# Expert stage of a two-layer trunk: gathered rows as high and low parts, another order around the router, eleven ring places

## The diff under test

- The transposed modulated rows are kept as `y_hi` (ACT copy to FP32R) and `y_lo` (DVE subtraction, four of 128x512); `sel` and `sel_s` become FP32R. Every gather is two FP32R products (high, low) for each one float32 product.
- On TensorE all four row transposes come before the wait for the router; the second gate crossing comes after the first gather; the first narrow gather moves from the last gate unit to the second up unit.
- On VectorE the split of the first gathered rows goes before the ranking of the experts (which ends in `order_ready` 2), and the low parts of units 2 and 3 behind it. The `place`/`now`/`full` copies move to GpSimd, which begins them at `order_ready` 3.
- On ScalarE the first gathered half is evacuated before the high part of unit 3.
- The ring has 11 places; the `fifth_raw` and `fifth_lo` places go, and the synchronizing engine's loop over pairs is unrolled.
- GpSimd's sums of modulation units reuse place 0 for the fifth sum.

```diff
-PAIR_RING = 12
+PAIR_RING = 11
+    POOL_PLACE = (0, 1, 2, 3, 0)
...
 # SyncE
-                elif r < PAIR_RING - 1:
+                elif r < PAIR_RING:
                     sp.wait_ge(split_used, S0)
-                elif r == PAIR_RING - 1:
-                    sp.wait_ge(crossed, len(CROSSINGS))
                 else:
                     sp.wait_ge(split_used, S0 + held_before[n] + 1)
...
-            with sp.Fori(1, PAIRS) as p:
...
+            for p in range(1, PAIRS):
+                wide, narrow = expert_at(p * 2, 1), expert_at(p * 2 + 1, 1)
+                for u in body[p]:
+                    q, who, kind, s, i = u
+                    sp.wait_ge(split_used, S0 + held_before[number[u]] + 1)
+                    load_pair_unit(number[u], kind, s, i, old if q < p else wide if who == "L" else narrow)
...
 # GpSimd
+            pool.wait_ge(order_ready, 3)
+            then(pool.tensor_copy(now[:, :], place[:, 0, 0:4]))
...
+            pool.tensor_copy(full_i[:, :], full[:, :]).then_inc(place_done, 1)
...
 # ScalarE
-                    act_e.activation(y[:, g, half * 512:(half + 1) * 512], bank[i][:, :], ACT.Copy).then_inc(ym_done, 1)
+                    act_e.activation(y_hi[:, g, half * 512:(half + 1) * 512], bank[i][:, :], ACT.Copy).then_inc(ym_done, 1)
...
+            evacuate_l(0, 0)
             pair_hi_of(3)
-            evacuate_l(0, 0)
             evacuate_l(0, 1)
...
 # VectorE
-            gate_half(4, 22, gate_f, 0, gate_f[:, 0:512], 4)
+            def modulated_low(j):
...
+                dve.tensor_tensor(y_lo[:, g, cs], bank[i][:, :], y_hi[:, g, cs].bitcast(F32), ALU.subtract).then_inc(ym_low, 1)
+            dve.wait_ge(pool_sums, 8 * len(POOL_SUMS))
+            modulated_low(0)
+            modulated_low(1)
             dve.wait_ge(pos_ready, 1)
...
             select(table[:, 0, :], sell_done)
+            modulated_low(2)
+            modulated_low(3)
+            gate_half(4, 22, gate_f, 0, gate_f[:, 0:512], 4)
+            split_l(0, 0)
+            split_l(0, 1)
...
             dve.tensor_copy(order_i[:, 1:E], rank).then_inc(order_ready, 1)
+            pair_lo_of(2)
+            pair_lo_of(3)
...
             gate_half(4, 23, gate_f, 1, gate_f[:, 512:1024], 4)
-            split_l(0, 0)
-            pair_lo_of(2)
-            split_l(0, 1)
-            pair_lo_of(3)
...
 # TensorE
-            for i in ROW_ORDER[0:3]:
+            for i in ROW_ORDER:
                 rows_of(i)
...
-                for k in range(4 * half, 4 * half + 4):
-                    for g in range(G):
-                        last = mm(bank[...], y[:, g, k * P:(k + 1) * P], sel[:, g, :], ...)
+                for rows in (y_hi, y_lo):
+                    if n == 0 and rows is y_lo:
+                        pe.wait_ge(ym_low, 2 * half + 2)
+                    for k in range(4 * half, 4 * half + 4):
+                        for g in range(G):
+                            last = mm(bank[...], rows[:, g, k * P:(k + 1) * P], sel[:, g, :], ...)
...
-            pe.wait_ge(ym_done, 2)
+            pe.wait_ge(ym_done, 4)
             gather_l(0, 0)
-            pe.wait_ge(ym_done, 4)
             gather_l(0, 1)
+            pe.wait_ge(gate_done, 7)
+            across(23, 4)
```

More of the change, by code:

```diff
@@ L258, in trunk_kernel @@
         taken[slot_of[n]].append(n)
-    assert len(number) == E * NU and BODY == 2 * NU and BODY % PAIR_RING == 0 and FIRST_BODY == BODY - 2
-    assert all(held_before[n] == n - PAIR_RING for n in range(FIRST_BODY, E * NU))
-    assert all(slot_of[n] == slot_of[n - BODY] for n in range(FIRST_BODY + BODY, E * NU))
+    assert len(number) == E * NU and BODY == 2 * NU and FIRST_BODY == BODY - 2
     def by_row_pairs(v):
@@ L295, in trunk_kernel @@
         fifth_hi = sb("fifth_hi", [P, UNIT], F32R)
[L296 to L299, removed]
+        y_lo = sb("y_lo", [P, G, D], F32R)
         x = sb("x", [P, G, D])
+        rows_high = ExitStack()
+        y_hi = sb("y_hi", [P, G, D], F32R, where=rows_high)
+        rows_high.close()
         y = sb("y", [P, G, D])
         mixed = ExitStack()
-        sel_s = sb("sel_s", [P, G, P], where=mixed)
+        sel_s = sb("sel_s", [P, G, P], F32R, where=mixed)
         sel_ts = sb("sel_ts", [P, T], F32R, where=mixed)
@@ L413, in trunk_kernel @@
         ye_lo = sb("ye_lo", [P, D], F32R, where=moe)
-        sel = sb("sel", [P, G, P], where=moe)
+        sel = sb("sel", [P, G, P], F32R, where=moe)
         sel_t = sb("sel_t", [P, T], F32R, where=moe)
@@ L483, in trunk_kernel @@
         sell_done = sem("sell_done"); sels_done = sem("sels_done"); now_done = sem("now_done")
-        ym_tp = sem("ym_tp"); ym_done = sem("ym_done")
+        ym_tp = sem("ym_tp"); ym_done = sem("ym_done"); ym_low = sem("ym_low")
         hgl_ready = sem("hgl_ready"); hgl_high = sem("hgl_high"); hgl_done = sem("hgl_done")
@@ L510, in trunk_kernel @@
         ring_raw = [raw[:, (N0 + i) % RAW, :] for i in range(RAW)] + [w_raw[:, i, :] for i in range(SPLIT)] + [
-            more_raw[:, :], fifth_raw[:, :]]
+            more_raw[:, :]]
         ring_low = [raw_low[:, (N0 + i) % RAW, :] for i in range(RAW)] + [w_lo[:, i, :] for i in range(SPLIT)] + [
-            more_lo[:, :], fifth_lo[:, :]]
+            more_lo[:, :]]
         ring_in = [unit_in[(N0 + i) % RAW] for i in range(RAW)] + more_in
@@ L618, in expert_at @@
                 sp.wait_ge(order_ready, 2)
-                return sp.value_load(order_i[0:1, bass.ds(q, 1)], min_val=least, max_val=E - 1)
+                return sp.value_load(order_i[0:1, q:q + 1] if isinstance(q, int) else order_i[0:1, bass.ds(q, 1)], min_val=least, max_val=E - 1)
             narrow = []
@@ L640, in _ @@
                 load_pair_unit(n, kind, s, i, 0 if who == "L" else narrow[0])
-            with sp.Fori(1, PAIRS) as p:
[L642 to L649, removed]
+            old = narrow[0]
+            for p in range(1, PAIRS):
[4 more added lines that the diff above has]
+                    load_pair_unit(number[u], kind, s, i, old if q < p else wide if who == "L" else narrow)
+                old = narrow
             sp.wait_ge(up_added, PAIRS * EC)
@@ L730, in _ @@
                 i, half = j // 2, j % 2
+                at = POOL_PLACE[i]
                 w = unit_view(n)
                 unit_wait(pool, n)
+                if half == 0 and at in POOL_PLACE[0:i]:
+                    pool.wait_ge(crossed, crossing_no[chunks.index(POOL_SUMS[POOL_PLACE.index(at)])])
                 for k in range(4):
@@ L735, in _ @@
                     if half == 0 and k == 0:
-                        ins = pool.tensor_scalar(pool_sum[:, i, :], w[:, k, :], ck, None, ALU.mult)
+                        ins = pool.tensor_scalar(pool_sum[:, at, :], w[:, k, :], ck, None, ALU.mult)
                     else:
@@ L742, in _ @@
                         pool.wait_ge(pool_terms, done - i)
-                        ins = pool.tensor_tensor(pool_sum[:, i, :], pool_sum[:, i, :], pool_sum[:, 5, :], ALU.add)
+                        ins = pool.tensor_tensor(pool_sum[:, at, :], pool_sum[:, at, :], pool_sum[:, 5, :], ALU.add)
                     ins.then_inc(pool_sums, 1)
+            pool.wait_ge(order_ready, 3)
+            then(pool.tensor_copy(now[:, :], place[:, 0, 0:4]))
+            then(pool.tensor_copy(now_s[:, :], place[:, 1, 0:4]))
+            then(pool.tensor_copy(place[:, E:2 * E, :], place[:, 0:E, :]))
+            for i, cap in enumerate((P, HALF)):
+                then(pool.tensor_scalar(place[:, E + i:2 * E:2, 0:G], place[:, i:E:2, 0:G], float(-cap), None, ALU.add))
+            then(pool.memset(place[:, 2 * E, :], ABSENT))
+            then(pool.tensor_scalar(full[:, :], place[:, 0, 5:6], place[:, E - 2, 5:6], None, ALU.max))
+            then(pool.tensor_scalar(full[:, :], place[:, E - 1, 5:6], float(P // HALF), full[:, 0:1], ALU.mult, ALU.max))
+            pool.tensor_copy(full_i[:, :], full[:, :]).then_inc(place_done, 1)
         @block.scalar
@@ L1023, in modulated_rows @@
                     act_e.wait_ge(ym_tp, j + 1)
-                    act_e.activation(y[:, g, half * 512:(half + 1) * 512], bank[i][:, :], ACT.Copy).then_inc(ym_done, 1)
+                    act_e.activation(y_hi[:, g, half * 512:(half + 1) * 512], bank[i][:, :], ACT.Copy).then_inc(ym_done, 1)
             pair_hi_of(1)
             pair_hi_of(2)
-            modulated_rows(range(3))
+            modulated_rows(range(4))
             act_e.wait_ge(rd_done, 1)
             act_e.activation(tw[:, :, 1], tw[:, :, 0], ACT.Exp).then_inc(re_done, 1)
-            modulated_rows(range(3, 4))
             def used(u):
@@ L1102, in pair @@
                     q, who, kind, s, i = u
+                    if number[u] == 4:
+                        act_e.wait_ge(crossed, len(CROSSINGS))
                     if number[u] >= 4:
@@ L1670, in _ @@
             dve.memset(order_i[:, 0:1], 0).then_inc(order_ready, 1)
-            gate_half(4, 22, gate_f, 0, gate_f[:, 0:512], 4)
+            def modulated_low(j):
```

(47 more changed lines are left out.)

## What the kernel has to compute

```python
h = rms_norm(x, g_ffn[layer]) * (1.0 + scale_f) + shift_f      # the "modulated rows", 256 x 1024
logits = h @ w_router + b_router
top_vals, top_idx = lax.top_k(logits, 2)
top_w = jax.nn.softmax(top_vals, axis=-1)
combine = sum(one_hot(top_idx, 8) * top_w[..., None], axis=1)
for e in range(8):
    out += combine[:, e:e+1] * ((silu(h @ w_gate[e]) * (h @ w_up[e])) @ w_down[e])
x = x + gate_f * out
```

## Baseline

| | before |
|---|---|
| median of 3 runs | 1358.99 us |
| profiled execution / its span | 1357.98 / 1356.2 us |
| TensorE busy | 1305.5 us (96%) |
| VectorE busy | 1242.2 us (92%) |
| ScalarE busy | 954.1 us (70%) |
| GpSimd busy | 140.6 us (10%) |
| bytes moved, mean rate | 467.14 MB, 344 GB/s |
| chain that ended last | PE 73%, DVE 22%, issue 2%, ACT 2%, DMA 1% |

### Profiler output for the unedited kernel

One profiled execution on the slowest core, in us unless ns is written; L12 is line 12 of the kernel. 1 busy time (PEld: TensorE's weight loads), 2 busy tenths in 40 slices (PEclk: granted clock), 3 DMA queues, 4 the chain that ended last, 5 costly groups with the idle time before them and its releaser, 6 DMA issues.

```text
span 1356.2 us, 17834 instructions
## 1 busy us (share of the span) xinstructions
PE 1305.5 (96%) x6825; PEld 1098.7 (81%) x6825; DVE 1242.2 (92%) x1079; ACT 954.1 (70%) x919; POOL 140.6 (10%) x134
## 2 busy tenths in 40 slices
PE   4999899999999999999999999999999999999996
PEld 4967799998877878878888878788878888888884
DVE  7888998987958689999999999999999999999997
ACT  5356533333646578888878797878897987888984
POOL 4099300000049000000000000000000000000000
PEclk8989999999998999999999999999999999999998
DMA  9961699987653479999999999999999999999991
GB/s 371 373 247 62 248 338 336 342 308 263 222 212 119 152 287 384 360 422 420 418 420 410 393 410 423 416 422 405 403 400 422 420 417 418 412 380 422 420 420 62
DMA packets 140434, 467.14 MB, mean 344 GB/s; under 512 B 8734, under 2 KB 10940, under 8 KB 126012
## 3 DMA queue, kind: packets, MB, share of 16 engines
q1 hardware_dynamic: 139856, 465.90, 87.7%
q10 hardware_dynamic: 492, 0.08, 0.0%
HBM read 464.90 MB, written 1.05 MB: 344 GB/s over the span
## 4 chain that ended last, share of the span: by engine, by line
PE 73%; DVE 22%; issue 2%; ACT 2%; DMA 1%; SPq 0%; DVEq 0%; ACTq 0%
DVE raw_low L1635 8%; PE bank L2550 7%; PE bank L2551 7%; PE bank L2555 7%; PE bank L2035 6%; PE bank L2037 6%; PE bank L2036 6%; PE bank L2567 4%; PE bank L2612 3%; PE bank L2614 3%; PE bank L2619 3%; PE bank L2563 3%; DVE w_lo L1635 2%; DVE ring_sum L1350 2%; DVE more_lo L1635 2%
## 5 line engine op out<-in xcount | busy, mean ns | idle before, releaser
L1635 DVE TENSOR_TENSOR raw_low<-raw,w_hi 128x2048 fp32r<-128x2048 f32 x118 | 266.1, 2283 | 4.6 <-ACT w_hi L809 4.5
L809 ACT ACTIVATE w_hi<-raw 128x2048 fp32r<-128x2048 f32 x118 | 224.1, 1918 | 43.8 <-PE bank L2619 22.4
L764 ACT ACTIVATE w_hi<-raw 128x2048 fp32r<-128x2048 f32 (+1 forms) x54 | 101.9, 1893 | 107.8 <-PE bank L2037 91.3
L1243 DVE TENSOR_TENSOR w_lo<-raw,w_hi 128x2048 fp32r<-128x2048 f32 (+1 forms) x54 | 123.2, 2285 | 21.7 <-ACT w_hi L764 21.3
L2035 PE MATMUL bank<-h_hi,w_hi 128*128 128x256 f32 x416 | 119.0, 286 | 0.8 <-DVE gate_m L1328 0.8
L2036 PE MATMUL bank<-h_lo,w_hi 128*128 128x256 f32 x416 | 117.7, 283 | 0.0
L2037 PE MATMUL bank<-h_hi,w_lo 128*128 128x256 f32 x416 | 117.7, 283 | 0.0
L1635 DVE TENSOR_TENSOR w_lo<-w_raw,w_hi 128x2048 fp32r<-128x2048 f32 x49 | 111.3, 2285 | 3.4 <-ACT w_hi L809 3.4
L2550 PE MATMUL bank<-w_hi,hg_hi 128*128 128x512 f32 x268 | 105.2, 393 | 1.1 <-issue 1.1
L2551 PE MATMUL bank<-w_hi,hg_lo 128*128 128x512 f32 x268 | 104.4, 390 | 0.0
L809 ACT ACTIVATE w_hi<-w_raw 128x2048 fp32r<-128x2048 f32 x49 | 93.2, 1919 | 8.3 <-PE bank L2555 8.3
(11 more groups left out here) (441 smaller groups left out, 3254.4 us busy)
## 6 DMA issues: line engine op xcount, KB each, us to landing
raw<-in_w_ex_up SPq DMA_DIRECT2D x99, 1024.0 KB, 8.8
raw<-in_w_ex_down SPq DMA_DIRECT2D x55, 1024.0 KB, 10.3
w_raw<-in_w_ex_down SPq DMA_DIRECT2D x50, 1024.0 KB, 10.4
raw<-in_w_ada SPq DMA_DIRECT2D x48, 1024.0 KB, 7.1
raw<-in_w_ex_gate SPq DMA_DIRECT2D x43, 1024.0 KB, 10.4
more_raw<-in_w_ex_gate SPq DMA_DIRECT2D x23, 1024.0 KB, 10.3
fifth_raw<-in_w_ex_gate SPq DMA_DIRECT2D x23, 1024.0 KB, 9.5
w_raw<-in_w_ex_gate SPq DMA_DIRECT2D x23, 1024.0 KB, 9.7
```

The source lines that it names most:

```text
L764: act_e.activation(w_hi[:, s % SPLIT, 0:words], raw[:, n % RAW, 0:words], ACT.Copy).then_inc(hi_done, 1)
L809: act_e.activation(dst, src, ACT.Copy).then_inc(hi_done, 1)
L1243: dve.tensor_tensor(w_lo[:, s % SPLIT, 0:words], raw[:, n % RAW, 0:words], w_hi[:, s % SPLIT, 0:words].bitcast(F32), ALU.subtract).then_in ...
L1635: dve.tensor_tensor(lo, src, hi.bitcast(F32), ALU.subtract).then_inc(lo_done, 1)
```

## A guess before measuring

TensorE, VectorE and DMA were taken to bound the expert stage together. A 0.4 us gain at the start, 1 to 2 us lost on VectorE and 0 us elsewhere gave 1359 + 1.5, about 1360 us, between 1352 and 1368.

## Timing with the edit

The kernel now needs 0.55% more time.

The changed kernel took 1364.66 us (median of 20 runs, 1361.65 to 1375.83) against 1357.64 us before on the same chips: a ratio of 1.0055 with a 95% interval of 1.0044 to 1.0066. It is slower by about half a per cent. The mean granted TensorE clock over those 20 runs was 0.985, against 0.989 for the kernel before in 19 runs on one chip.

The account below looks back on a forecast made before the run.

Parts of the forecast that it names:

- The step on VectorE: First pair: four subtractions and waiting for the late half delay unit 4's low part some 3 us; 1 to 2 us lost.
- The gathers: Expert stage: high and low parts make 32 records again, about the same 3.7 us, eight times over: 0 us.
- the cheaper one-pass record: Gathers: a one-pass record costs half of 0.115 us, saving about 15 us over eight; time 1350 us; no separate chance.
- the one slower than float32: Gathers: one-pass products of few columns run slower than float32 ones, giving about 1370 us; no separate chance.
- 0.4 us was to be gained: Start, TensorE: the first expert product moves from 489.16 to about 488.7 us, a gain of 0.4 us.
- The ring: Weight loads, eleven places: a load is issued one unit later, about 2.5 us; counted 0 us, tail of a few.

Follow-up runs that it names:

- the kernel with both edits: Changed kernel with the first narrow gather back behind the last gate unit and ten spare float32 products in TensorE's two gaps: 1364.56 us, ratio 1.0045.

## Review

### Why the prediction was right, and where its sum fell short

The forecast was 1360 us, within 1% of before and on the slow side; the kernel took 1364.66 us, 0.55% slower. The range held it, but the forecast loss of about 1.5 us was some 7 us. Part of that is luck: nothing in the sum stood for TensorE's clock, and the range was wide enough to take it.

**The main cause is the new order on VectorE:** the ranking of the experts stands behind the split of the first gathered rows, and that split waits for ScalarE. In a kernel with the change, but with spare products in TensorE's gaps and the first narrow gather (that of the pair's small expert) put back to its old place, moving the ranking ahead of the split took the ratio to the kernel before from 1.0045 (1.0029 to 1.0061) to 1.0003 (0.9991 to 1.0015). VectorE's low part of unit 4, the fifth weight unit of the first expert, came 25.2 us behind the router's first product instead of 27.3 (24.5 before the change). By the runs this is the largest step that any edit made. It was not tried on the changed kernel alone, and part of it goes through the clock: of the 3.2 us that the first pair gained in the two profiles, 1.3 us is a wait of TensorE for VectorE and about 1.7 us a fall of the clock that followed in one profile and not in the other. By these marks, one profile each, the order weighs about as much as the fall of the clock ahead of the first wide gather (3.2 us against 2.9).

**The step on VectorE was right, and low at most by a little.** The forecast said that the low part of unit 4 would come some 3 us later, because half of the first gathered rows waits on ScalarE behind the copy of unit 3 and the ranking waits for them, and that 1 to 2 us of it would be lost. In the changed kernel it came 4.7 us later, and 2.8 us later with the clock kept full by spare products: the delay itself was forecast well. With the clock full the late half does stand behind the copy of unit 3, as forecast; in the changed kernel that copy was done a microsecond earlier, and ScalarE waited 1.02 us for TensorE's slowed gather. What it costs is about what was forecast as long as the clock holds: 2.1 us of the delay taken back brought the narrow transposes, a later mark of the first pair, 3.2 us sooner, of which about 1.5 us is left without the fall of the clock that went with it. By that measure the 2.8 us are worth about 2 us.

**The gathers were counted as 0 us, and here the sum failed.** That the time of a gather follows its 32 records and not its passes was right: at full clock 32 one-pass records of 128 columns took 3.76 us (484.04 to 487.80 us with the spare products; 3.73 in float32) and 32 of 64 columns 3.65 us (3.68 in float32). So neither rival of the forecast came true, the cheaper one-pass record or the one slower than float32. What was missed is TensorE's clock, which the forecast did not look at. It falls in two places:

- Ahead of the first wide gather (that of the pair's large expert). With all row transposes moved in front of the router's wait and the second gate crossing behind the gather, TensorE stood 1.62 us, worked 2.3 us on the first crossing and on products of 8 columns, stood 1.08 us, and in the changed kernel's profile the clock then went to 1.2 GHz from about 483 to 493 us. Before the change it stood 2.07 us in the first gap, had no second one, and the clock did not fall. So the first expert product came 17.5 us behind the router's first instead of 15.4, where 0.4 us was to be gained. With ten spare products in those gaps the clock stayed at 2.4 GHz there, the product came at 14.7 us, the narrow transposes 2.9 us sooner, and the ratio fell from 1.0055 to 1.0034 (the two intervals overlap). With this gather made in float32 and the gaps left bare the clock fell as well.
- At the end of one-pass narrow gathers of the later pairs: behind 9 of 18 in six profiles, about 1.6 us for a short fall and 3.2 us for one twice as long. None of the three in the changed kernel's own profile is among them, so what they cost its other executions is not shown. With all gathers in float32 there was none, and the ratio went from 1.0003 to 0.9988. The two intervals overlap, so this size is less sure than the order's.

The Trainium skill (TensorE: Matmul & The Clock Gate, section "What's actually happening") says that the throttled state is the default and that activity releases it. The filled gaps agree with that. The trace adds that records without a gap need not bring the clock back: from 484 to 488 us TensorE shows 4.00 us of matmul in 4.00 us, and the clock stays at 0.50.

**The ring was counted as 0 us, and nothing in the whole speaks against it.** In the changed kernel the loads stand still from 484 to 496 us. The kernel with eleven places, all orders mended and float32 gathers shows such a stop too (4 and 33 GB/s from 484 to 492 us) and took 0.9988 of the time before. Twelve places were not tried by themselves.

**The late narrow gather, not priced in the forecast, shows no cost in the time.** It held ScalarE for 7.8 us; put back alone, that wait fell to 3.0 us and the kernel took 1365.92 us, a ratio of 1.0068. Put back with the clock full, the narrow transposes came 1.2 us sooner in one profile, and the ratio did not fall (1.0034 to 1.0045).

Taken one upon another, the edits moved the ratio from 1.0055 to 1.0034 (spare products), 1.0045 (narrow gather back), 1.0003 (ranking ahead of the split) and 0.9988 (float32 gathers), each with an interval of 0.1 to 0.2% to either side. What each would be worth on the changed kernel alone is shown for the first two only.

### What to carry to other kernels

Where an engine is busy for the rest of the program, an operation that waits, put in front of its stream, can cost its wait; put work whose inputs are ready (here the ranking) into the wait, ahead of the operation that waits. When matmuls are split into more and smaller passes, count records, and then look at the granted clock behind them: a stretch of small products or bare gaps can slow the large products that follow. Undo orders together before judging a part, since one late engine can hide another.

### What the hardware showed that was not expected

- The clock can be at 1.2 GHz while the records of TensorE leave no gap (484 to 488 us in the changed kernel), and in 9 of 18 cases it fell at the end of 3.65 us of one-pass 64-column products in the middle of a stage in which TensorE is otherwise full. The same gather in float32, with as many records in 3.68 us, was followed by a fall in none of 6.
- A copy of 128x4 words on GpSimd took 8.93 us in the changed kernel's timeline, while VectorE ran four subtractions from 500.83 to 509.72 us; in the kernel with both edits the same copy took 8.92 us and again ended within 0.1 us of VectorE's fourth subtraction, and with the ranking ahead of the split 2.31 us, ending with the first. Spans on GpSimd are rough, and nothing waited for it:

```profile
500.84 8.93 POOL L747 COPY now_s<-place 128x4 f32<-128x4 f32 x1
```
